# Mixers of a hybrid decoder trunk: pooling chunks projected ahead of the value tiles, VectorE's chains interleaved

**Profile.** How to read it: one execution, slowest core, us unless ns; L and a number is a source line. 1 busy time by engine, 2 the same in 40 slices (tenths; PEclk the granted TensorE clock), 3 DMA queues, 4 the chain that set the end, 5 groups by cost and what they waited for, 6 DMA issues and landing times.

```text
span 2587.3 us, 42589 instructions; the slowest of 8 cores (2576.8 to 2587.3 us)
## 1 busy us (share of the span) xinstructions
PE 2472.5 (96%) x12512; PEld 1151.6 (45%) x12512; DVE 2055.1 (79%) x3593; ACT 1075.6 (42%) x1728; POOL 723.8 (28%) x1054
## 2 busy tenths in 40 slices
PE   3899999999999999999999999999999999999998
PEld 1444444444444444444444444444444444444443
DVE  2688878878787887787878888778788888777887
ACT  1445434334443543343444453434344454343323
POOL 4241222212343231221234323222124422132221
PEclk7999999999999999999999999999999999999999
DMA  9012637536313164452730334636352034274562
GB/s 220 16 19 40 106 64 118 82 58 106 55 41 58 25 112 78 75 100 41 124 59 17 58 59 82 106 52 119 60 93 42 17 58 85 47 131 80 100 131 82
DMA packets 56191, 195.20 MB, mean 75 GB/s; under 512 B 8464, under 2 KB 8592, under 8 KB 55968
## 3 DMA queue, kind: packets, MB, share of 16 engines
q0 software_dynamic: 48480, 167.24, 38.5%
q1 hardware_dynamic: 7488, 25.25, 3.2%
HBM read 348.83 MB, written 8.39 MB: 138 GB/s over the span
## 4 chain that ended last, share of the span: by engine, by line
PE 79%; DVE 8%; issue 6%; DMA 3%; another core or an unknown queue 1%; POOL 1%; ACT 1%; DVEq 0%; POOLq 0%; ACTq 0%
PE P L317 36%; PE P L361 23%; PE P L275 9%; PE P L312 7%; PE P L251 2%; PE P L265 2%; DMA W<-w_gu_t 2%; DVE SM L600 1%; PE P L295 1%; DMA VW<-w_v 1%; DVE SM L605 1%; DVE X L690 1%; DVE TR L632 1%; DMA W<-w_o_t 0%
## 5 line engine op out<-in xcount | busy, mean ns | idle before, releaser
L361 PE MATMUL P<-W,BIG 128*128 128x512 bf16 x2816 | 617.1, 379 | 0.0
L361 PEld LDWEIGHTS P<-W,BIG 128*128 128x128 bf16 x2816 | 273.8, 98 | 322.6
L275 PE MATMUL P<-XT,W 128*128 128x512 bf16 x1792 | 408.9, 382 | 7.2 <-DVE BIG L662 7.2
L690 DVE SCALAR_TENSOR_TENSOR X<-X,P 128x512 f32<-128x512 f32 x384 | 258.4, 685 | 148.4 <-PE P L361 122.7
L317 PE MATMUL P<-XT,VW 128*128 128x512 bf16 x1408 | 333.0, 380 | 13.6 <-DVE W L753 13.6
L317 PE MATMUL P<-XT,W 128*128 128x512 bf16 x1408 | 333.8, 380 | 8.4 <-DVE ER L774 7.6
L317 PE MATMUL P<-TR,W 128*128 128x512 bf16 x1408 | 332.6, 379 | 1.9 <-DVE VR L759 1.9
L479 ACT ACTIVATE SQ<-X,MV 128x1024 bf16<-128x1024 f32 x128 | 147.2, 1150 | 302.1 <-DVE MV L698 302.1
L275 PEld LDWEIGHTS P<-XT,W 128*128 128x128 bf16 x1792 | 172.0, 98 | 212.4 <-issue 20.3
L312 PE MATMUL P<-W,BIG 128*128 128x512 bf16 x1024 | 227.3, 379 | 0.9 <-DMA W<-w_o_t 0.7
L497 ACT ACTIVATE VR<-P 128x512 f32<-128x512 f32 x176 | 105.0, 597 | 288.2 <-PE P L317 288.2
(11 more groups left out here) (90 smaller groups left out, 3364.6 us busy)
## 6 DMA issues: line engine op xcount, KB each, us to landing
W<-w_gu_t POOLq DMA_DIRECT2D x176, 512.0 KB, 11.7
W<-w_dn_t POOLq DMA_DIRECT2D x88, 512.0 KB, 5.7
W<-w_chunks POOLq DMA_DIRECT2D x28, 512.0 KB, 9.9
X<-x SPq DMA_DIRECT2D x16, 512.0 KB, 35.4
W<-w_o_t POOLq DMA_DIRECT2D x16, 512.0 KB, 9.3
out<-X SPq DMA_DIRECT2D x16, 512.0 KB, 2.7
GBUF<-ln_g SPq DMA_DIRECT2D x8, 512.0 KB, 5.7
BBUF<-ln_b SPq DMA_DIRECT2D x8, 512.0 KB, 8.4
```

Source lines behind the costliest of these rows:

```text
L275: r = e.matmul(o[:], lhsT=w[:, half, k, :], rhs=XT[:, k, n * 512:(n + 1) * 512], start=(k == 0), stop=(k == 7))
L361: r = e.matmul(o[:], lhsT=ACT_[:, k, i * 128:(i + 1) * 128], rhs=ws[k // 2][:, k % 2, nh * 512:(nh + 1) * 512], start=(k == 0), stop=(k == ...
L690: e.scalar_tensor_tensor(out=xs, in0=xs, scalar=alpha, in1=PS[where[("o", k)]][:], op0=ALU.mult, op1=ALU.add, accum_out=None if kn is None ...
```

**Timings so far.**

- time, median of 3: 2589.35 us (2589.05 to 2605.05)
- the profiled execution: span of the slowest core: 2587.3 us (cores: 2576.8 to 2587.3)
- TensorE busy: 2472.5 us, 96%
- VectorE busy: 2055.1 us, 79%
- ScalarE busy: 1075.6 us, 42%
- GpSimd busy: 723.8 us, 28%
- TensorE's share of the chain that ended last: 79%
- TensorE's longest single wait: 32.1 us, for the pooling weights
- granted TensorE clock, core 7: 0.989

**Computes.**

```python
for l in range(4):                                   # x: (8, 2048, 1024) float32
    proj = x @ w_in[l]                               # xa, gb, gc: 384 each, p: 256, u and v: 384 each
    z  = gc * xa                                     # short gated convolution, causal, 3 taps
    ya = gb * (w0 * z[t-2] + w1 * z[t-1] + w2 * z[t])
    d  = mean(p over the last 2, 4, 8 or 16 tokens) - p   # a window for each group of 64 channels
    yb = (d @ w_pool[g]) * pool_scale
    u, v = gelu(u), gelu(v)
    v  = (v - mean(v)) * rsqrt(var(v) + 1e-5) * g    # over heads of 64
    yc = u * (tril(w_spatial[h]) @ v + b_spatial)    # within chunks of 128 tokens
    h  = LayerNorm(ALPHA * x + concat(ya, yb, yc) @ w_o)
    x  = LayerNorm(ALPHA * h + (silu(h @ w_gate) * (h @ w_up)) @ w_down)
```

**Change tried.** In each group of tokens TensorE computes the two pooling chunks ahead of the four value tiles instead of behind them; the first pooling product stands ahead of the first xa chunk, the second behind it, where they stood behind the first and the second gb chunk. The transposes of layer 0 are moved by one place. ScalarE's order follows. On VectorE the pooling of both chunks is cut into window, difference and head, which stand between the statistics and the normalisations of the value tiles; each pair of convolution taps is cut in two, with other work between. GpSimd adds the pooling windows ahead of the value subtractions. Epsilon is added in the instruction that forms the variance, ScalarE's square is scaled by 0.125, and the separate addition of epsilon on GpSimd is gone; the square of the mean no longer waits for the mean. The hunks with the names of tiles and semaphores are left out.

```diff
--- before.py
+++ after.py
...
@@ -267,6 +266,8 @@
 
             def chunk(l, n, c, j, signal, done, value):
                 pos, half = CHUNK_AT[(c, j)]
+                if c == "p" and j == 0:
+                    e.wait_ge(a_xt, 4 * n + 4 if l == 0 else xtile(l - 1, 1, 4 * n + 3) + 1)
                 if n == 0 and half == 0:
                     e.wait_ge(d_w[slot(l, pos)], loaded(l, pos))
                 o = bank((c, l, n, j), done, value)
@@ -387,26 +388,27 @@
             for l in range(DEPTH):
                 for n in range(NG):
                     first = l == 0 and n < NG - 1
+                    chunk(l, n, "p", 0, m_p, a_p, pair(l, n, 0) + 1)
+                    chunk(l, n, "p", 1, m_p, a_p, pair(l, n, 1) + 1)
                     for t in range(4):
                         value_tile(l, 4 * n + t)
-                    chunk(l, n, "p", 0, m_p, a_p, pair(l, n, 0) + 1)
-                    chunk(l, n, "p", 1, m_p, a_p, pair(l, n, 1) + 1)
                     if l > 0 and n < 3:
                         transposes(xtile(l - 1, 1, (11, 13, 14)[n]))
+                    pool_out(l, n, 0)
                     for j in range(3):
                         chunk(l, n, "xa", j, m_xa, a_xa, triple(l, n, j) + 1)
+                        if j == 0:
+                            pool_out(l, n, 1)
                         chunk(l, n, "gc", j, m_gc, v_z, triple(l, n, j) + 1)
                         chunk(l, n, "gb", j, m_gb, v_conv, triple(l, n, j) + 1)
-                        if j < 2:
-                            pool_out(l, n, j)
-                        if first and j > 0:
-                            transposes(4 * n + 3 + j)
+                        if first and j == 2:
+                            transposes(4 * n + 4)
                         if l > 0 and n == 2 and j == 0:
                             transposes(xtile(l - 1, 1, 15))
                     for j in range(3):
                         chunk(l, n, "u", j, m_u, a_u, triple(l, n, j) + 1)
-                        if first and j < 2:
-                            transposes(4 * n + 6 + j)
+                        if first:
+                            transposes(4 * n + 5 + j)
                         spatial(l, n, j)
                     if l > 0 and n == 0:
                         transposes(xtile(l - 1, 1, 12))
@@ -441,7 +443,7 @@
                 p = PS[where[("v", k)]]
                 e.activation(out=VB[k % 4], in_=p[:, 0:SW], func=AF.Gelu).then_inc(a_vg, 1)
                 e.wait_ge(a_vg, k + 1)
-                e.activation(out=p[:, 0:SW], in_=VB[k % 4], func=AF.Square).then_inc(a_vq, 1)
+                e.activation(out=p[:, 0:SW], in_=VB[k % 4], func=AF.Square, scale=0.125).then_inc(a_vq, 1)
 
             def pool_in(l, n, c):
                 e.wait_ge(m_p, pair(l, n, c) + 1)
@@ -516,7 +518,7 @@
                 e.wait_ge(v_c12, g + 1)
                 e.activation(out=PS[where[("fy", g)]][:], in_=FV[g % 2], func=AF.Silu).then_inc(a_g2, 1)
 
-            e.wait_ge(g_init, 5)
+            e.wait_ge(g_init, 4)
             load_table(AF.Gelu)
             for q in range(4):
                 evict(q)
@@ -525,10 +527,10 @@
                     first = l == 0 and n < NG - 1
                     if n == 0 and l > 0:
                         evict(xtile(l - 1, 1, 10))
+                    pool_in(l, n, 0)
+                    pool_in(l, n, 1)
                     for t in range(4):
                         value_gelu(l, 4 * n + t)
-                    pool_in(l, n, 0)
-                    pool_in(l, n, 1)
                     if l > 0 and n < 3:
                         if n == 0:
                             squares(l - 1, 1, 15)
@@ -536,21 +538,22 @@
                         evict(xtile(l - 1, 1, (11, 13, 14)[n]))
                         if n == 2:
                             cast(l - 1, 1, 15)
+                    if n == 0:
+                        e.wait_ge(d_par, 48 * (l + 1))
+                    pool_out(l, n, 0)
                     for j in range(3):
                         conv_xa(l, n, j)
-                        if n == 0 and j == 0:
-                            e.wait_ge(d_par, 48 * (l + 1))
+                        if j == 0:
+                            pool_out(l, n, 1)
                         conv_tap(l, n, j)
-                        if j < 2:
-                            pool_out(l, n, j)
-                        if first and j > 0:
-                            evict(4 * n + 3 + j)
+                        if first and j == 2:
+                            evict(4 * n + 4)
                         if l > 0 and n == 2 and j == 0:
                             evict(xtile(l - 1, 1, 15))
                     for j in range(3):
                         gate_gelu(l, n, j)
-                        if first and j < 2:
-                            evict(4 * n + 6 + j)
+                        if first:
+                            evict(4 * n + 5 + j)
                     if n < 2 and l > 0:
                         cast(l - 1, 1, 13 + n)
                     if n == 0 and l > 0:
@@ -591,7 +594,6 @@
                                     cast(l, 1, 8 * h + i - 3)
 
         def vector_program(e):
-            chain = [0]
 
             def value_stats(l, i):
                 k = vtile(l, i)
@@ -600,12 +602,11 @@
                 e.tensor_reduce(out=r(0), in_=v3(VB[k % 4]), axis=AX, op=ALU.add).then_inc(v_sum, 1)
                 e.tensor_reduce(out=r(1), in_=v3(PS[where[("v", k)]][:, 0:SW]), axis=AX, op=ALU.add).then_inc(v_sum, 1)
                 e.wait_ge(v_sum, 2 * k + 1)
+                e.scalar_tensor_tensor(out=r(3), in0=r(0), scalar=1.0 / 4096, in1=r(0), op0=ALU.mult, op1=ALU.mult).then_inc(v_m2, 1)
                 e.tensor_scalar(out=r(2), in0=r(0), scalar1=1.0 / 64, scalar2=None, op0=ALU.mult).then_inc(v_mean, 1)
-                e.wait_ge(v_mean, k + 1)
-                e.tensor_tensor(out=r(3), in0=r(2), in1=r(2), op=ALU.mult).then_inc(v_m2, 1)
                 e.wait_ge(v_m2, k + 1)
                 e.wait_ge(v_sum, 2 * k + 2)
-                e.scalar_tensor_tensor(out=r(4), in0=r(1), scalar=1.0 / 64, in1=r(3), op0=ALU.mult, op1=ALU.subtract).then_inc(v_var, 1)
+                e.scalar_tensor_tensor(out=r(4), in0=r(1), scalar=EPS, in1=r(3), op0=ALU.add, op1=ALU.subtract).then_inc(v_var, 1)
 
             def value_norm(l, i):
                 k = vtile(l, i)
@@ -615,29 +616,40 @@
                     e.wait_ge(m_sg, 3 * ((k - 5) // 4) + 3)
                 e.tensor_tensor(out=v3(VN[k % 5][:]), in0=v3(VB[k % 4]), in1=SM[k % 6][:, 6, :].unsqueeze(2).to_broadcast([128, 6, 64]), op=ALU.mult).then_inc(v_vn, 1)
 
-            def follow(inst):
-
-                chain[0] += 1
-                inst.then_inc(v_pch, 1)
-
-            def pooling(l, n, c):
+            def window(l, n, c):
+
                 z, ta, tb = tset(l, n, c)
-                e.wait_ge(g_padd, pair(l, n, c) + 1)
                 sh, st = (2, 3) if c == 0 else (8, 15)
-                if c == 1:
-                    follow(e.tensor_tensor(out=tb[:, 3:528], in0=ta[:, 3:528], in1=ta[:, 1:526], op=ALU.add))
-                    e.wait_ge(v_pch, chain[0])
-                    follow(e.tensor_tensor(out=ta[:, 7:528], in0=tb[:, 7:528], in1=tb[:, 3:524], op=ALU.add))
-                    e.wait_ge(v_pch, chain[0])
-                follow(e.scalar_tensor_tensor(out=tb[:, st:528], in0=ta[:, st - sh:528 - sh], scalar=FLAG[:, 0:1], in1=ta[:, st:528], op0=ALU.mult, op1=ALU.add))
-                e.wait_ge(v_pch, chain[0])
+                e.scalar_tensor_tensor(out=tb[:, st:528], in0=ta[:, st - sh:528 - sh], scalar=FLAG[:, 0:1], in1=ta[:, st:528], op0=ALU.mult, op1=ALU.add).then_inc(v_pwin, 1)
+
+            def difference(l, n, c):
+                z, ta, tb = tset(l, n, c)
+                e.wait_ge(v_pwin, pair(l, n, c) + 1)
                 db = ta.bitcast(BF16)
                 d = e.scalar_tensor_tensor(out=db[:, 0:512], in0=tb[:, 16:528], scalar=PINVW[:, c:c + 1], in1=z[:, 16:528], op0=ALU.mult, op1=ALU.subtract)
+                if n > 0:
+                    d.then_inc(v_pd, 1)
+                else:
+                    e.tensor_tensor(out=ta[:, 512:528], in0=tb[:, 16:32], in1=PINV[:, c, :], op=ALU.mult).then_inc(v_phead, 1)
+
+            def head(l, n, c):
                 if n == 0:
-                    follow(e.tensor_tensor(out=ta[:, 512:528], in0=tb[:, 16:32], in1=PINV[:, c, :], op=ALU.mult))
-                    e.wait_ge(v_pch, chain[0])
-                    d = e.tensor_tensor(out=db[:, 0:16], in0=ta[:, 512:528], in1=z[:, 16:32], op=ALU.subtract)
-                d.then_inc(v_pd, 1)
+                    z, ta, tb = tset(l, n, c)
+                    e.wait_ge(v_phead, 2 * l + c + 1)
+                    e.tensor_tensor(out=ta.bitcast(BF16)[:, 0:16], in0=ta[:, 512:528], in1=z[:, 16:32], op=ALU.subtract).then_inc(v_pd, 1)
+
+            def pooling(l, n):
+                z, ta, tb = tset(l, n, 1)
+                e.wait_ge(g_padd, pair(l, n, 0) + 1)
```

(82 more changed lines are left out.)

**After the run.** New time over old: 1.0056, so slower.

The changed kernel takes 1.0056 times as long as the kernel before (95% interval 1.0046 to 1.0066): about 2605 us beside 2590. So it is slower by some 15 us, where a gain of 8 us was forecast. Executions in which a whole die ran disturbed are left out of every comparison here.

What follows compares the result with a forecast made beforehand. TensorE was taken to set the time, stalling in the mixers only where VectorE's chain is late. The sum was 2589 - 17 + 7 + 3 = 2582 us, with the likeliest case put at 2581 us, range 2568 to 2594 us.

Steps and rivals of the forecast that it cites:

- 7 us on the 24 matmuls: Layer 0: 24 matmuls that ran in the shadow of the pooling weights' transfer now run behind it, 7 us given back.
- The 7.40 us of its row: Layer 0, kernel before: profiled time of the like 24 matmuls right behind the pooling weights' wait, used to size the loss.
- 11.1 us of waits for the pooling results: TensorE's 6.5 + 4.6 us waits for the pooling difference, to go nearly whole by projecting pooling chunks four value tiles earlier.
- TensorE stalling in the mixers only where VectorE's chain is late: Mixers: the stalls the change aims at, 25.6 us within reach, of which 17 us were counted as gained.
- Half of 14.5 us: Convolution output's bank wait (7.2 us) and layer 0's x casts (7.3 us): woven VectorE chains should take perhaps half.
- strongest way to the other side: VectorE stuck in pooling, late statistics hold banks, weaving only moves waits: 5 us gained, 12 given back, 2596 us.
- estimate of 3 us for the evictions: Layer 0: each group's last transposes come just ahead of the pooling chunk reading them; three times about 1 us lost.

**Why the prediction was wrong.**

The forecast was 2581 us within 2568 to 2594; it came out at about 2605. The main cause: the change asked for two pooling products earlier than their inputs were ready, and issued two kinds of weight loads later than they were needed. A kernel with the new orders but these four placements altered takes 0.9998 times the time of the kernel before (0.9970 to 1.0026), against 1.0056 for the change (1.0046 to 1.0066). In three parts:

- **The first pooling product of layer 0.** It waits for the pooling weights whatever stands ahead of it: until 67.25 us before, 65.21 after and 64.27 with the products put back. The forecast put 7 us on the 24 matmuls that now stand behind it instead of ahead. That was right in kind and too large: with the two products of that group put back, the faster core of each pair took 4.9 us less, the slower 4.6, and the whole 2600.3 us. The 7.40 us of its row were for the 24 matmuls right behind the wait, which run in part at the lower clock in either order. With the products put back, the 24 right behind the wait took 7.92 us (granted clock 0.66 over that stretch) and the next 24 took 5.34 at a granted clock of 1.00; the move adds 24 of the latter.
- **The second pooling product, and the chunk weights, in the first group of layers 1 to 3.** The forecast had TensorE's 11.1 us of waits for the pooling results gone "nearly whole", because the pooling chunks are projected earlier. This is the step that failed first. The waits rose to 16.7 us: starting the producer earlier did not help, since the consumer was moved earlier too, to one 1.89 us chunk behind the first product. VectorE had value statistics ahead of the difference and the head, and ran both beside GpSimd's subtraction of the mean, where they took 1.31 and 0.81 us instead of 0.74 and 0.16. Behind that wait hid another: GpSimd's loads of the chunk weights came 15.7 instead of 9.7 us after the layer's start. With the loads issued early the kernel took 1.0059 times the time of the kernel before, with the second product behind the first gb chunk 1.0071, and with both 1.0027. With both, the three first groups of layers 1 to 3 came down from 109.6 us on the faster cores and 113.1 on the slower to 102.2 on all.
- **The first load of the output projection's weights (w_o).** GpSimd issues it 12.7 instead of 14.7 us before the end of the mixers. The slower core of a pair then waits at the output projection, 2.23 us in layer 0. With that load alone moved up, the slower cores came from 14.6 us above the kernel before to 11.4, and the faster ones stayed (8.2 and 8.7). The four output projections went from 240.7 to 235.9 us on the slower cores. The time, 1.0048 (1.0032 to 1.0064), can't be told from the change's 1.0056, so this part rests on the spans and on the wait that is gone.

The forecast put GpSimd's order of issue at nothing, without a reason: it had TensorE stalling in the mixers only where VectorE's chain is late. It also read only the slowest core, which does not show that the two cores of a pair wait for loads differently; the slower of each pair lost 6 us more than the faster.

Other steps. Half of 14.5 us was expected from woven chains on VectorE, and that was undersized: the 7.3 us of waits for the casts of x went wholly, and the 7.2 us for the convolution's output fell to 4.2, together 10.3 us. That the weaving did it is not shown, as the change also moved the transposes that wait for the casts. But 4.9 us of waits for banks held by late value statistics came in their place. This is the mechanism that the forecast had named as its strongest way to the other side, VectorE stuck in the pooling while value tiles come, there at 2596 us. The estimate of 3 us for the evictions ahead of the pooling chunks was right: 3.3 us in three waits of up to 1.1. In layer 0 the second and third group did get shorter, 76.0 to 74.2 us together on the faster cores, of which about 1.7 us is a spell of the lower clock that is not there after the change. In layers 1 to 3 no group gained as much as 0.3 us.

Left open: whether the second product, moved back in the first groups alone, would keep the 7 us won there without the 3 us that the other groups lost, and how much of the wait goes when VectorE's head does not run beside GpSimd's subtraction. Open is also what the epsilon and the shorter chain of statistics bring alone. VectorE's 28 us less of busy time did not show in the time, and no run changed them by themselves. Nor is it shown why the slower cores still lose 4 to 7 us in the second slab of the first feed-forward half, before the change (396.7 us against 392.6) and after it (399.3 against 392.8).

**What to carry to other kernels.**

Moving a consumer earlier pays only if all its inputs move with it: list for each moved operation what it waits for, the DMA first, and what stands in its shadow now. When one engine's order changes, read off where the other engines put their loads, for a load written behind late work was issued late here too (15.7 instead of 9.7 us after the layer's start). Where an edit removes a wait and the time stays, look for a second wait behind it, and remove both before judging either. On eight cores, read the faster and the slower core of a pair apart.

**What the runs showed of the hardware.**

- Two neighbouring cores that run the same program come out of step, one of them always behind: by 9.8 us on the mean before (2577.6 and 2587.4), 16.2 after, and 7.4 with both kinds of loads early. Of the stages of the mixers and the output projection, they differ most in the two that start with fresh weights: 109.6 and 113.1 us in the first groups of layers 1 to 3, 235.9 and 240.7 in the projections, and 299.0 on both in the other groups. The Trainium skill ("Trainium Architecture — The Big Picture", The hierarchy (trn2)) says that cores 0 and 1, 2 and 3, and so on share one HBM stack. The pairing of the spans agrees with it; that the stack is what they contend for is argued and not shown.
- VectorE can be held up by GpSimd. In the changed kernel the pooling head (two inputs of 128x16) took 0.16 us in the four cases in which no subtraction of GpSimd (128x384, f32) ran beside it, and 0.81 us in the four in which one ran beside it, on the slowest core started 0.05 us before; the difference took 0.74 and 1.31 us, sixteen times each, and these counts and times are the same on every core. In the kernel before, heads that had started 0.14 us ahead of such a subtraction took 0.17 us, so a head that was first lost nothing. That it was the overlap is read from these lengths; no run took it away.
- A few microseconds of idling can cost clock as well. In the changed kernel, around the 3.55 us wait for chunk weights (stretch, its length, busy times of the engines, granted clock, DMA share, GB/s):

```profile
719.40:723.00 3.60, 0.05 (x2) 0.04 (x2) 0.00 (x0) 0.61 (x2) 2.89 (x4) 1.00 1.06 149
723.00:726.50 3.50, 3.50 (x9) 1.30 (x10) 3.01 (x6) 1.88 (x3) 0.99 (x3) 0.52 1.04 205
726.50:731.00 4.50, 4.50 (x22) 2.03 (x21) 2.12 (x4) 1.32 (x2) 0.31 (x2) 1.00 1.06 212
```

TensorE idled for 3.6 us, and then 9 matmuls took 3.50 us at the lower of its two levels, 1.2 GHz (0.52 of 2.4 GHz over this stretch); behind it 22 took 4.50 us. So this wait cost 3.55 us and about 1.7 us more. On the faster core 1 the same wait was 1.21 us, and the 48 matmuls behind it took 10.52 us instead of 12.21. In the two kernels with the loads early and the second product later, the first groups of layers 1 to 3 show no such spell on any core.
